# First FFN's gate and up projections of a decoder trunk on 8 cores: block products by Strassen's scheme, and the order of the first loads

**Trace summary.** The page is one execution under the profiler, slowest core; times in us unless marked ns, Lnnn a source line. Parts: engine busy times, 40 slices in busy tenths (PEclk is TensorE's granted clock), DMA queues, the critical chain, the costliest instruction groups (busy, mean ns, idle before and its releaser), DMA issues.

```text
span 881.0 us, 9545 instructions; the slowest of 8 cores (876.7 to 881.0 us)
## 1 busy us (share of the span) xinstructions
PE 839.9 (95%) x4100; PEld 608.3 (69%) x4100; DVE 453.0 (51%) x427; ACT 335.9 (38%) x319; POOL 33.3 (4%) x36
## 2 busy tenths in 40 slices
PE   3999999999999999997999999999999999999984
PEld 3788888888888888884877877555565556657541
DVE  3322233222222333389657356888888888853113
ACT  3322222222222222214646263777757776620000
POOL 1000000000000000024200000000000000000000
PEclk9999999999999999999999999999999999999999
DMA  8722222222222222453543569999999999999992
GB/s 265 245 90 90 92 93 96 95 96 96 96 95 96 96 96 83 110 183 119 183 153 119 175 208 337 330 344 344 341 319 347 346 343 337 329 338 336 340 340 97
DMA packets 26841, 181.47 MB, mean 206 GB/s; under 512 B 3292, under 2 KB 3420, under 8 KB 6576
## 3 DMA queue, kind: packets, MB, share of 16 engines
q1 hardware_dynamic: 25504, 176.82, 58.6%
q0 software_dynamic: 1296, 4.05, 1.8%
HBM read 180.60 MB, written 0.26 MB: 205 GB/s over the span
## 4 chain that ended last, share of the span: by engine, by line
PE 80%; issue 9%; DVE 5%; ACT 2%; DMA 2%; POOL 1%; SPq 0%; POOLq 0%; DVEq 0%; ACTq 0%
PE ps L466 25%; PE ps L467 25%; PE ps L468 25%; DMA xn<-x_tokens 2%; DVE w_lo L1342 2%; PE ps L824 1%; PE ps L477 1%; POOL rstd L1753 1%; DVE stats L1383 1%; PE ps L716 1%; PE ps L892 1%; DVE xn L1380 1%; DVE xn L1398 1%; POOL w_lo L1761 1%; PE ps L739 0%
## 5 line engine op out<-in xcount | busy, mean ns | idle before, releaser
L1342 DVE TENSOR_TENSOR w_lo<-raw,w_hi 128x2048 fp32r<-128x2048 f32 (+1 forms) x57 | 130.5, 2290 | 128.6 <-ACT w_hi L1062 128.4
L466 PE MATMUL ps<-xT_hi,w_hi 128*128 128x512 f32 x384 | 154.1, 401 | 3.9 <-DVE w_lo L1415 3.0
L467 PE MATMUL ps<-xT_lo,w_hi 128*128 128x512 f32 x384 | 152.7, 398 | 0.0
L468 PE MATMUL ps<-xT_hi,w_lo 128*128 128x512 f32 x384 | 152.6, 397 | 0.0
L1062 ACT ACTIVATE w_hi<-raw 128x2048 fp32r<-128x2048 f32 (+1 forms) x57 | 106.4, 1866 | 115.3 <-PE ps L468 111.7
L1342 DVE TENSOR_TENSOR w_lo<-raw_more,w_hi 128x2048 fp32r<-128x2048 f32 x41 | 93.9, 2291 | 13.9 <-ACT w_hi L1062 13.9
L466 PE MATMUL ps<-w_hi,xo_hi 128*66 128x512 f32 x224 | 89.1, 398 | 0.0
L466 PEld LDWEIGHTS ps<-xT_hi,w_hi 128*128 128x128 f32 x384 | 72.7, 189 | 22.9 <-issue 3.9
L467 PE MATMUL ps<-w_lo,xo_hi 128*66 128x512 f32 x224 | 88.4, 395 | 0.0
L468 PE MATMUL ps<-w_hi,xo_lo 128*66 128x512 f32 x224 | 88.0, 393 | 0.0
L467 PEld LDWEIGHTS ps<-xT_lo,w_hi 128*128 128x128 f32 x384 | 72.7, 189 | 18.1 <-issue 0.5
(11 more groups left out here) (194 smaller groups left out, 1052.9 us busy)
## 6 DMA issues: line engine op xcount, KB each, us to landing
raw<-stream SPq DMA_DIRECT2D x57, 1024.0 KB, 7.0
raw_more<-stream SPq DMA_DIRECT2D x56, 1024.0 KB, 18.8
raw_block<-stream SPq DMA_DIRECT2D x39, 1024.0 KB, 18.1
raw_freed<-stream SPq DMA_DIRECT2D x6, 1024.0 KB, 33.2
raw<-stream SPq DMA_DIRECT2D x6, 768.0 KB, 4.8
xn<-x_tokens SPq DMA_DIRECT2D x4, 512.0 KB, 10.2
raw_block<-stream SPq DMA_DIRECT2D x2, 576.0 KB, 15.0
raw<-stream SPq DMA_DIRECT2D x2, 512.0 KB, 15.0
```

Of the source, the lines that this page charges most:

```text
L466: pe.matmul(dst, left[0], right[0], start=first, stop=False, **more)
L467: pe.matmul(dst, left[0], right[1], start=False, stop=False, **more)
L468: return pe.matmul(dst, left[1], right[0], start=False, stop=last, **more)
L1342: dve.tensor_tensor(w_lo[u % SLOTS][:, cut], raw[RAW_SLOT[u]][:, cut], w_hi[u % SLOTS][:, cut], ALU.subtract).then_inc(w_lo_done, 1)
```

**Starting point.**

- median of 3 runs: 883.21 us (882.89 to 884.1)
- profiled execution, its own time: 882.82 us
- its span (slowest core, 7): 881.0 us; cores 876.7 to 881.0 us
- TensorE busy (share of span): 839.9 us (95%)
- VectorE busy: 453.0 us (51%)
- ScalarE busy: 335.9 us (38%)
- chain that ended last: PE 80%, issue 9%, DVE 5%, ACT 2%, DMA 2%

**Computes.**

```python
def swiglu(x, w_gate, w_up, w_down):
    return (jax.nn.silu(x @ w_gate) * (x @ w_up)) @ w_down

# D_MODEL = 1024, SEQ = 512, D_FF = 2816, DEPTH = 2, float32
for layer in range(DEPTH):
    f1 = swiglu(x, ffn_w_gate[layer, 0], ffn_w_up[layer, 0], ffn_w_down[layer, 0])
    x = layer_norm(DEEPNORM_ALPHA * x + 0.5 * f1, ln_g[layer, 0], ln_b[layer, 0])
    m = attention_group_mixer(x, ...) if layer % 2 == 0 else short_conv_mixer(x, ...)
    x = layer_norm(DEEPNORM_ALPHA * x + m, ln_g[layer, 1], ln_b[layer, 1])
    f2 = swiglu(x, ffn_w_gate[layer, 1], ffn_w_up[layer, 1], ffn_w_down[layer, 1])
    x = layer_norm(DEEPNORM_ALPHA * x + 0.5 * f2, ln_g[layer, 2], ln_b[layer, 2])
```

**Patch.** Units 2 to 21 of gate and up are computed by Strassen's scheme in Winograd's form. A unit (1024 x 256 weights) is taken as four blocks of 512 x 128, the tokens as blocks of 512 (model) x 256 (tokens). VectorE makes four sums of weight blocks for each unit (`make_sums`) and, once, four sums of token blocks (T1 to T4). Seven block products of 4 x 3 = 12 matmuls of 256 columns take the place of eight of that size, which stood as 48 matmuls of 512 columns. Some products are added up in one PSUM bank; three stages of such a sum are copied out by ScalarE (`keep_part`) between its products, and VectorE adds four corners (`corner11` to `corner21`). Units 0 and 1 keep eight block products, of 256 columns each. The low parts of the weight blocks are written over the raw weights, and the buffer is free for the next load when the unit's products are done. The token tiles, whose room the blocks use, are loaded a second time for the residual when gate and up are done. At the start, loads go in the order tiles 0 and 1, first half of unit 0, tiles 2 and 3, second half; GpSimd's loads of gains wait for unit 0.

```diff
 FIRST_CUTS = (slice(0, UNIT // 2), slice(UNIT // 2, UNIT))
+A11, A12, A21, A22 = range(4)
+H_A11, H_A12, H_A22, H_S1, H_S2, H_S3, H_S4 = range(7)
+S1, S2, S3, S4 = range(4)
+K4 = KT // 2
+TOK = S // 2
+FIRST_STRASSEN = 2
+D_P1, D_P6, D_P2, D_P5, D_P3 = range(1, 6)
+K_P1, K_U2, K_U4 = range(1, 4)
+C_11, C_22, C_12, C_21 = range(1, 5)
+def products(u, n):
+    return 5 * (u - FIRST_STRASSEN) + n
+def kept_parts(u, n):
+    return 3 * (u - FIRST_STRASSEN) + n
+def corners(u, n):
+    return 4 * (u - FIRST_STRASSEN) + n
+def lo_a_count(u):
+    return u + 2
+def product_banks(u):
+    return tuple(u % 2 + 2 * n for n in range(4))
 def ffn_units(base):
...
@@ -443,15 +522,20 @@
                 sp.dma_start(xn[:, t, :], x[t * P:(t + 1) * P, :]).then_inc(x_in[t], 16)
             sp.dma_start(ident, consts[:, C_IDENT:C_IDENT + P]).then_inc(ident_in, 16)
-            for t in range(TT):
-                load_x(t)
-            for cut, part in zip(FIRST_CUTS, first_in):
+            for half, (cut, part) in enumerate(zip(FIRST_CUTS, first_in)):
+                for t in (2 * half, 2 * half + 1):
+                    load_x(t)
                 sp.dma_start(raw[0][:, cut], stream[0, :, cut]).then_inc(part, 16)
             load_unit(1)
             load_unit(2)
             sp.dma_start(cst[:, P:C_COLS], consts[:, P:C_COLS]).then_inc(consts_in, 16)
             sp.dma_start(taps[:], taps_in).then_inc(consts_in, 16)
             for u in range(SLOTS, UNITS):
+                if u == U_DOWN + 2:
+                    sp.wait_ge(product_done, products(U_DOWN - 1, D_P3))
+                    for t in range(TT):
+                        load_x(t)
                 load_unit(u)
             for half in range(2):
                 cut = slice(half * HALF, (half + 1) * HALF)
...
-            pe.wait_ge(xT_ready, 2 * TT)
-            for i in range(CHUNKS):
-                for n, (read, last) in enumerate(((silu_done, silu_done), (h_done, h_done))):
-                    u = 2 * i + n
-                    if u == 0:
-                        pe.wait_ge(first_lo_done, 1)
-                    else:
-                        wait_unit(u)
-                    hi, lo = words(u, KT)
-                    for c in range(2):
-                        if i >= 2:
-                            pe.wait_ge(read, 2 * (i - 2) + c + 1)
-                        cut = slice(c * P, (c + 1) * P)
-                        for kt in range(KT):
-                            if (u, c, kt) == (0, 0, KT // 2):
-                                wait_unit(u)
-                            mm = product3(ps[:, 4 * (i % 2) + 2 * n + c, :], (hi[:, kt, cut], lo[:, kt, cut]),
-                                          (xT_hi[:, kt, :], xT_lo[:, kt, :]), kt == 0, kt == KT - 1)
-                        mm.then_inc((half_done, unit_done)[c], 1)
+            def block_product(dst, hi, lo, block, first, last):
+                for q in range(K4):
+                    mm = product3(dst, (hi[:, q, :], lo[:, q, :]), (xb_hi[block][:, q, :], xb_lo[block][:, q, :]),
+                                  first and q == 0, last and q == K4 - 1, skip_group_check=True)
+                return mm
+            def plain_quarter(u, f, k):
+                bank = (1, 5)[u] + 2 * f
+                dst = ps[:, bank, k * TOK:(k + 1) * TOK]
+                for j in range(2):
+                    b = 2 * f + j
+                    if u == 0 and k == 0:
+                        if f == 0:
+                            pe.wait_ge(a_lo_done, j + 1)
+                            pe.wait_ge(xb_ready, 3 + j)
+                        elif j == 0:
+                            pe.wait_ge(w_lo_done, 1)
+                    elif u == 0 and f == 0:
+                        pe.wait_ge(xb_ready, 7 + j)
+                    mm = block_product(dst, left7_hi[u][:, b, :, :], a_lo[u][:, b, :, :], ("B11", "B21", "B12", "B22")[2 * k + j],
+                                       j == 0, j == 1)
+                return mm
+            turn_first(0)
+            turn_first(1)
+            turn_first(2)
+            pe.wait_ge(xb_copied, 2)
+            plain_quarter(0, 0, 0)
+            turn_first(3)
+            pe.wait_ge(xb_copied, 4)
+            plain_quarter(0, 1, 0)
+            plain_quarter(0, 0, 1)
+            plain_quarter(0, 1, 1).then_inc(unit_done, 1)
+            pe.wait_ge(t_made, 3)
+            wait_unit(1)
+            for k in range(2):
+                for f in range(2):
+                    mm = plain_quarter(1, f, k)
+            mm.then_inc(unit_done, 1)
+            def product4(u):
+                pe.wait_ge(corner_done, corners(u, C_22))
+                if u == FIRST_STRASSEN:
+                    pe.wait_ge(xb_ready, 12)
+                block_product(ps[:, product_banks(u)[2], 0:TOK], left7_hi[u % 2][:, H_A22, :, :],
+                              a_lo[u % SLOTS][:, A22, :, :], "T4", False, True).then_inc(unit_done, 1)
+            for u in range(FIRST_STRASSEN, U_DOWN):
+                ra, rb, rc, rd = (ps[:, b, 0:TOK] for b in product_banks(u))
+                hi, lo, s_lo = left7_hi[u % 2], a_lo[u % SLOTS], sums_lo[u % 2]
+                pe.wait_ge(a_lo_done, lo_a_count(u))
+                if u == FIRST_STRASSEN + 1:
+                    pe.wait_ge(h_done, 2)
+                block_product(ra, hi[:, H_A11, :, :], lo[:, A11, :, :], "B11", True, False).then_inc(product_done, 1)
+                if u > FIRST_STRASSEN:
+                    product4(u - 1)
+                wait_unit(u)
+                pe.wait_ge(part_kept, kept_parts(u, K_P1))
+                if u == FIRST_STRASSEN:
+                    pe.wait_ge(xb_ready, 11)
+                block_product(ra, hi[:, H_S2, :, :], s_lo[:, S2, :, :], "T2", False, False).then_inc(product_done, 1)
+                block_product(rb, hi[:, H_A12, :, :], lo[:, A12, :, :], "B21", True, True).then_inc(product_done, 1)
+                block_product(rc, hi[:, H_S3, :, :], s_lo[:, S3, :, :], "T3", True, False)
+                pe.wait_ge(part_kept, kept_parts(u, K_U2))
+                block_product(ra, hi[:, H_S1, :, :], s_lo[:, S1, :, :], "T1", False, True).then_inc(product_done, 1)
+                block_product(rd, hi[:, H_S4, :, :], s_lo[:, S4, :, :], "B22", True, True).then_inc(product_done, 1)
+            product4(U_DOWN - 1)
             def project_down(u, t, half, f, first, last):
                 j = u - U_DOWN
...
-            split_hi(1)
-            split_hi(2)
-            for i in range(CHUNKS):
-                for c in range(2):
-                    act.wait_ge(*((half_done, 2 * i + 1) if c == 0 else done(2 * i)))
-                    if i >= 1:
-                        act.wait_ge(h_done, 2 * (i - 1) + c + 1)
-                    act.activation(gs[:, c, :], ps[:, 4 * (i % 2) + c, :], ACT.Silu).then_inc(silu_done, 1)
-                split_hi(2 * i + 3)
-                if i in (3, 4):
-                    left_high(i - 3)
-                split_hi(2 * i + 4)
+            def first_block_hi(t, half):
+                block = ("B11", "B21", "B12", "B22")[2 * (t // 2) + half]
+                cut = slice(t % 2 * P, (t % 2 + 1) * P)
+                act.wait_ge(turned, 2 * t + half + 1)
+                act.activation(xb_hi[block][:, :, cut], ps[:, 2 * t + half, :].rearrange("p (k n) -> p k n", k=K4),
+                               ACT.Copy).then_inc(xb_hi_done, 1)
+            def first_block_copy(t, half):
+                act.wait_ge(xb_ready, 2 * t + half + 1)
+                block = ("B11", "B21")[half] if t < 2 else "T3"
+                act.activation(xb_full[block][:, :, t % 2 * P:(t % 2 + 1) * P],
+                               ps[:, 2 * t + half, :].rearrange("p (k n) -> p k n", k=K4),
+                               ACT.Copy).then_inc(xb_copied, 1)
+            def blocks_hi(u, dst, src, signal):
+                act.activation(left7_hi[u % 2][:, dst, :, :], blocks4(u)[:, src, :, :], ACT.Copy).then_inc(signal, 1)
+            for half in range(2):
+                first_block_hi(0, half)
+            for half in range(2):
+                first_block_copy(0, half)
+            for half in range(2):
+                first_block_hi(1, half)
+            act.wait_ge(first_in[0], 16)
+            for b in (A11, A12):
+                blocks_hi(0, slice(b, b + 1), slice(b, b + 1), a_hi_done)
+            for half in range(2):
+                first_block_copy(1, half)
+            for half in range(2):
+                first_block_hi(2, half)
+            act.wait_ge(first_in[1], 16)
+            blocks_hi(0, slice(A21, A22 + 1), slice(A21, A22 + 1), w_hi_done)
+            for half in range(2):
+                first_block_hi(3, half)
+            for t in (2, 3):
+                first_block_copy(t, 0)
+            act.wait_ge(raw_full[RAW_SLOT[1]], 16 * RAW_FILL[1])
+            blocks_hi(1, slice(A11, A12 + 1), slice(A11, A12 + 1), a_hi_done)
+            blocks_hi(1, slice(A21, A22 + 1), slice(A21, A22 + 1), w_hi_done)
```

(224 more changed lines are left out.)

70 lines of the change are left out of this document (41 added, 29 removed).

**Predicted.** TensorE was taken to bound gate and up. From 883.2 us, 26 came off for the products and 5 for the start, with 2 added for token sums and 4 for waiting: 858 us, range 851 to 869.

**Effect.** Run time went down by 3.8%.

The changed kernel takes 850.25 us (median), the kernel before 883.63 us in the same rounds. The ratio is 0.9616, 95% interval 0.96 to 0.9633: 33.4 us less by the two medians, 33.9 by the ratio. The forecast was 858 us, with a range of 851 to 869. The direction holds, and the gain is 8 us larger than forecast; the time lies just under the range. (The chip has a slower state, in which the cores of a die show a lower granted clock; one of the four runs of the changed kernel, 881.43 us, fell in it, and every ratio in this document leaves such runs out.)

What follows compares the result with a forecast made beforehand.

Steps and rivals of the forecast that it cites:

- What bounds the stage: Gate and up: TensorE bounds the kernel, busy all 90 us from 70 to 160 us at full granted clock.
- The products, 26 us: Gate and up: a Strassen unit takes 9.9 us instead of 11.2, 1.3 us less, 26 us over 20 units.
- The waiting, 4 us: Strassen units: VectorE nearly full, 9.6 to 10 us against TensorE's 9.9; 0.2 us of waiting per unit, 4 in all.
- The token sums, 2 us: Before the first Strassen unit: making the token sums delays unit 2 and gives back perhaps 2 us.
- The start, 5 us: Kernel start: TensorE begins with two token tiles and half a unit instead of waiting until 21.41 us; some 5 us less.
- Later stages shift as a whole: After gate and up: the later stages move as a whole, with no separate term in the sum.
- The second load of the tokens: After gate and up: reloading the tokens falls where the queue is light; no cost entered.
- The way to end slower: Strassen units: VectorE late at TensorE's PSUM-copy and corner waits, 1.5 us per unit, 30 us, giving 887 us; slower 0.04.

**Why the prediction had the direction right and the size wrong.**

The measured outcome, 33.9 us less by the ratio, has two causes. Seven block products in place of eight, with TensorE hardly held up between them, are most of it: with a product of 12 matmuls put back into each of the 20 Strassen units, the time went from a ratio of 0.9616 to one of 0.9936 of the kernel before, 28.3 us. The earlier first product is the rest: with the old load order and the old early loads of gains put back, it went to 0.9706, 8.0 us. The two sum to 36.3 us, 2.4 over the gain. The changed kernel has 1.9 us of waiting in gate and up that the kernel before has not, and the two differences are good to about 2.5 and 3.5 us, so the sums agree as far as they can be read.

The forecast took 26 us off for the products and 5 for the start, and added 2 for the sums of tokens and 4 for waiting, which gave 858 us; 850.25 were measured, and the sum missed by 8 us, with every term off to the same side. The step that failed in its reasoning is the waiting: VectorE was taken to be nearly full, and it wasn't. Term by term:

- **What bounds the stage: right.** The forecast said that TensorE sets the pace of gate and up. It did before (90 us busy of 90) and after (100 of 100, at a granted clock of 1.00), with VectorE at 87 us of 100.
- **The products, 26 us: right in mechanism, 2 us too small.** From matmuls of 288 columns at 0.132 us, 0.118 us was taken for 256 columns; measured are 0.1167, or 9.80 us a unit where one of the kernel before takes 11.20, and 28 us over 20. Half of the 0.233 us that 512 columns took in the kernel before would have been the better estimate. As "TensorE: Matmul & The Clock Gate" in the Trainium skill has it (section Back-to-back issue gap), 256 columns take 262 cycles of 2.4 GHz, 109 ns, in isolation; these matmuls, each with its own weight load, started 117 ns apart, 7% more, so the measurement decides.
- **The waiting, 4 us: twice too large, and for a reason that doesn't hold.** This is the step that failed in its reasoning. VectorE was called nearly full, since its operations' durations add up to 9.4 us of the unit's 9.9. Durations overlap: two operations of 0.69 us start 0.60 us apart, the unit's work takes 8.6 us, and 1.2 us of 9.8 are idle. With one more sum per unit the kernel lost 2.3 us where a full VectorE would have lost 14. What TensorE waited, from the start of unit 2 (38.3 us) to down (236.1), is 197.9 - 20 x 9.80 = 1.9 us in all, and not a little in every unit, as the forecast had it: 0.75 us at the second product of the first Strassen unit and 0.37 at its fifth, each for the copy of a part out of PSUM, and 0.74 at the very last product, for a corner of VectorE's. Between these places there is no gap.
- **The token sums, 2 us: not on the path.** VectorE and ScalarE made them while TensorE worked on units 0 and 1; they were ready at 32.2 us, 8 us before their first use. TensorE's gap at that place was for a copy, and is counted above.
- **The start, 5 us: too small.** The first product moved from 21.4 to 13.6 us on the two cores profiled, 7.8 us. The forecast spoke of two tiles and half a unit; it left out the line that makes GpSimd's loads of gains (1.38 MB) wait for unit 0. With that line alone taken out, the first product came 6.2 us later and the kernel took 5.8 us more; with the load order alone put back, 2.4 and 3.4 us; with both, 6.9 and 8.0. Even so it came 1.5 us earlier than in the kernel before (19.8 us for 21.3, medians of the eight cores), and no run takes that apart.
- **Later stages shift as a whole: right, up to the last microseconds.** The second turning of the tokens comes 34.7 us earlier, and so does the start of the last eight matmuls (34.65). Those took 3.68 us in place of 1.94 on the slowest core, at a granted clock of 0.50, so that its span is 32.9 us shorter and not 34.7. The second load of the tokens, which was to fall where the queue is light, cost nothing that shows: down took 117.3 us for 117.6.
- **The way to end slower (1.5 us of handoffs per unit): didn't come.** It takes more work on VectorE to bring it about: with three more sums per unit TensorE waited 18.6 us for ScalarE's copies, and the kernel lost 25.5 us.

Added up on the profiled cores: 7.8 for the start, 26.5 for gate and up (28.0 for the products, less 1.9 of waits, with 0.4 from the two plain units), 0.3 for down, less 1.8 at the end, are 32.9 us.

The terms missed on the same side: two doubts (a full VectorE with its handoffs, the token sums) were entered as costs that came by half or not at all, and both gains were taken too small. The low end of the range, 851, left no room for all of them at once.

**What to carry to other kernels.**

Where a helper engine is said to be full, add up the distances between the starts of its back-to-back operations, not their durations; then ask what each stretch of its idle time waits for, for only some of it is free. Here 0.66 us of 1.2 took in more work, and the 0.56 us ahead of the bounding engine's own result mostly did not. When work is taken off an engine that is busy without a gap, take the whole of it as the gain unless a row shows what will hold the engine up. At a kernel's start, count every load that is issued by any queue: here 1.38 MB that nobody needed for long put the first product off by 6.2 us, and the order of the loads that were needed by 2.4.

**What the runs showed of the hardware.**

- VectorE's fp32 operation on two tensors took 0.69 us at 512 elements and 2.29 at 2048, but the next began 0.60 and 2.20 us after it. "VectorE: DVE Perf Modes" in the Trainium skill gives (N + 151)/0.96 ns for the duration (section The TRN2 errata), 691 and 2291 ns, and the trace agrees. In the section The DRAIN you can't avoid that page of the Trainium skill says both that the next operation waits for the pipe to empty and that one that isn't held (made to wait for all earlier ones) starts earlier; the starts here, 0.09 us before the recorded end of the operation ahead, go with the second.
- Matmuls with 128x128 weights kept the same time per column at 256 as at 512 columns: they started 0.1167 us and 0.2333 us apart. The load of the next weights, 0.19 us by itself, added nothing that shows to either.
- The first 13 or so matmuls of the products took nearly twice as long as the later ones: 512 columns every 0.43 us (later 0.233) until 27.1 us in the kernel before, 256 columns every 0.21 us (later 0.117) until 16.3 us in the changed one. That phase took 5.7 us there, after a wait of 2.98 us, and 2.7 us here. The lower of the clock's two levels, 1.2 GHz in place of 2.4, would look like this, but the granted clock in the windows is 1.00 in both stretches, so it was seen in the starts alone.
- TensorE's pace can be a little lower with no wait shown and a granted clock of 1.00. From 155 to 200 us all cores of the changed kernel ran 388 or 389 matmuls. With one sum more per unit six cores ran 385 or 386 and two 377 or 378; on one of those two every matmul started 0.120 us after the one before. With the eighth product put back, three cores ran 384 or 385, 0.118 us apart on the one read. The cause stays open.
